# Stacking the sample tokens' high and low parts in the key and value projection

### What does this kernel compute?

```python
if li == N_A_LAYERS - 1:
    shared = (rmsnorm(x, norm_kv) @ w_kv).reshape(B, T, N_GROUPS, 2, HEADS_PER_GROUP, HEAD_DIM)
```

### What was edited?

The 64 sample tokens' high and low parts are copied next to each other into `hS`, one stationary tile of 128 columns for each of the eight contraction blocks. `hS` lies in two halves over `rstd` and `ta`/`tb`. For the sample tile, two matmuls (with the weights' high part and their low part) take the place of three. The bank's rows 0 to 63 then hold high x (high + low), and its rows 64 to 127 low x (high + low), so that the product low x low is now included. ScalarE scales rows 64 to 127 into the staging tile, and VectorE adds the scaled rows 0 to 63 to it. The tokens' square sums are made for rows 64 to 127 too, so that both halves find their scale; the square roots and reciprocals of the tokens become one instruction each where they were two, here and in the final norm.

```diff
+    at[0] = rstd_at
+    hSa = place("hSa", [P, 4, P], f32r)
+    at[0] = ta_at
+    hSb = place("hSb", [P, 4, P], f32r)
+    hS = (hSa, hSb)
...
ScalarE, std_tokens
-            nc.scalar.activation(rstdT[:, 0:4], ps[:, 6, 0:4], ACT.Sqrt, scale=1.0 / D, bias=eps[:, 0:1])
-            nc.scalar.activation(rstdT[0:SMP, 4:5], ps[0:SMP, 6, 4:5], ACT.Sqrt, scale=1.0 / D,
-                                 bias=eps[0:SMP, 0:1]).then_inc(S["stdT_ready"], 1)
+            nc.scalar.activation(rstdT[:, 0:TT], ps[:, 6, 0:TT], ACT.Sqrt, scale=1.0 / D, bias=eps[:, 0:1]
+                                 ).then_inc(S["stdT_ready"], 1)
...
ScalarE, the projection
         std_tokens("kv")
+        act.wait_ge(S["h_ready"], HB["kv"] + KD)
+        act.wait_ge(S["sq_ready"], SQ["kv"])
+        for x in range(2):
+            for src, c in ((hH, 0), (hL, SMP)):
+                nx = nc.scalar.copy(hS[x][:, :, c:c + SMP], src[:, 4 * x:4 * x + 4, 1, HALF - SMP:HALF].bitcast(f32))
+            nx.then_inc(S["hs_ready"], 1)
         for n in range(6):
             for s in range(4):
                 split_high(CB["kv"] + 4 * n + 2 + s, (s + 2) % 4, SIZE["kv"] if n < 5 or s < 2 else NEXT_SIZE["kv"])
+                if s == 3:
+                    act.wait_ge(S["pe_chunk"], CB["kv"] + 4 * n + 4)
+                    act.wait_ge(S["kv_evac"], 5 * n + 5)
+                    if n >= 2:
+                        act.wait_ge(S[f"kv_out{n % 2}"], 32 * (n // 2))
+                    nc.scalar.mul(kvst[0:SMP, n % 2, 4, :], ps[SMP:P, 4, :], rstdT[SMP:P, 4:5]).then_inc(S["kv_low"], 1)
...
VectorE, the projection
-                    for t in range(TT):
-                        r = P if t < 4 else SMP
-                        nc.vector.tensor_scalar(kvst[0:r, n % 2, t, :], ps[0:r, t, :], rstdT[0:r, t:t + 1], None,
-                                                ALU.mult).then_inc(S["kv_evac"], 1)
+                    for t in range(4):
+                        nc.vector.tensor_scalar(kvst[:, n % 2, t, :], ps[:, t, :], rstdT[:, t:t + 1], None, ALU.mult
+                                                ).then_inc(S["kv_evac"], 1)
+                    dve.wait_ge(S["kv_low"], n + 1)
+                    nc.vector.scalar_tensor_tensor(kvst[0:SMP, n % 2, 4, :], ps[0:SMP, 4, :], rstdT[0:SMP, 4:5],
+                                                   kvst[0:SMP, n % 2, 4, :], ALU.mult, ALU.add).then_inc(S["kv_evac"], 1)
...
TensorE, square_sum_tokens
+            nc.tensor.matmul(ps[SMP:P, 6, 4:TT], t_[:, SEQ:TOK], ones[:, 0:1], start=True, stop=True
+                             ).then_inc(S["ssT_done"], 1)
...
TensorE, the projection
                 for t in range(TT):
-                    r = P if t < 4 else SMP
                     if s == 0:
                         pe.wait_ge(S["kv_evac"], n * 5 + (t + 1))
+                        if t == 4:
+                            pe.wait_ge(S["hs_ready"], 2)
                     for k2 in range(2):
                         k = 2 * s + k2
-                        xh, xl = hHf[:, k, t * P:t * P + r], hLf[:, k, t * P:t * P + r]
                         a, b = wH[:, s % 2, k2 * AW:(k2 + 1) * AW], wL[:, s % 2, k2 * AW:(k2 + 1) * AW]
-                        nc.tensor.matmul(ps[0:r, t, :], xh, a, start=k == 0, stop=False)
-                        nc.tensor.matmul(ps[0:r, t, :], xh, b, start=False, stop=False)
-                        nx = nc.tensor.matmul(ps[0:r, t, :], xl, a, start=False, stop=k == KD - 1)
+                        if t < 4:
+                            xh, xl = hHf[:, k, t * P:(t + 1) * P], hLf[:, k, t * P:(t + 1) * P]
+                            nc.tensor.matmul(ps[:, t, :], xh, a, start=k == 0, stop=False)
+                            nc.tensor.matmul(ps[:, t, :], xh, b, start=False, stop=False)
+                            nx = nc.tensor.matmul(ps[:, t, :], xl, a, start=False, stop=k == KD - 1)
+                        else:
+                            both = hS[k // 4][:, k % 4, :]
+                            nc.tensor.matmul(ps[:, t, :], both, a, start=k == 0, stop=False)
+                            nx = nc.tensor.matmul(ps[:, t, :], both, b, start=False, stop=k == KD - 1)
                 nx.then_inc(S["pe_chunk"], 1)
```

More of the change, by code:

```diff
@@ L268, in trunk_program @@
     blk = place("blk", [P, 22, BLK])
+    rstd_at = at[0]
     rstd = place("rstd", [P, 2, HALF])
@@ L272, in trunk_program @@
     ones = place("ones", [P, P])
+    ta_at = at[0]
     ta = place("ta", [P, 2, HALF])
@@ L276, in trunk_program @@
     rstdT = place("rstdT", [P, 8])
+    keep = at[0]
+    at[0] = rstd_at
+    hSa = place("hSa", [P, 4, P], f32r)
+    at[0] = ta_at
+    hSb = place("hSb", [P, 4, P], f32r)
+    at[0] = keep
+    hS = (hSa, hSb)
     void = place("void", [P, 2])
@@ L416, in trunk_program @@
         c12_out silu_in px_ready
-        sq_ready ss_done std_ready ssT_done stdT_ready silu_done act_in act_h act_ready ident_ready
+        sq_ready ss_done std_ready ssT_done stdT_ready silu_done act_in act_h act_ready kv_low hs_ready ident_ready
         consts_ready par_t par_ready x_t b_mm b_ev sel_ready glu_done st_t st_ready u_ready u_t u_ev
@@ L1529, in _ @@
         dve.wait_ge(S["stdT_ready"], 1)
-        me.mark(nc.vector.reciprocal(rstdT[:, 0:4], rstdT[:, 0:4]))
-        nc.vector.reciprocal(rstdT[0:SMP, 4:5], rstdT[0:SMP, 4:5]).then_inc(S["kv_evac"], 5)
-        me.wait()
+        nc.vector.reciprocal(rstdT[:, 0:TT], rstdT[:, 0:TT]).then_inc(S["kv_evac"], 5)
         dve.wait_ge(S["kv_evac"], 5)
@@ L1685, in _ @@
         dve.wait_ge(S["stdT_ready"], 2)
-        me.mark(nc.vector.reciprocal(rstdT[:, 0:4], rstdT[:, 0:4]))
-        me.mark(nc.vector.reciprocal(rstdT[0:SMP, 4:5], rstdT[0:SMP, 4:5]))
+        me.mark(nc.vector.reciprocal(rstdT[:, 0:TT], rstdT[:, 0:TT]))
         me.wait()
-        me.wait(1)
         for t in range(TT):
@@ L1723, in square_sum_tokens @@
                 r = P if t < 4 else SMP
-                nx = nc.tensor.matmul(ps[0:r, 6, t:t + 1], t_[:, t * P:t * P + r], ones[:, 0:1], start=True, stop=True)
-            nx.then_inc(S["ssT_done"], 1)
+                nc.tensor.matmul(ps[0:r, 6, t:t + 1], t_[:, t * P:t * P + r], ones[:, 0:1], start=True, stop=True)
+            nc.tensor.matmul(ps[SMP:P, 6, 4:TT], t_[:, SEQ:TOK], ones[:, 0:1], start=True, stop=True
+                             ).then_inc(S["ssT_done"], 1)
         def in_phase(ph):
```

### What did one profiled run look like?

One profiled execution on the slowest core, in us unless ns is written; L12 is line 12 of the kernel. 1 busy time (PEld: TensorE's weight loads), 2 busy tenths in 40 slices (PEclk: granted clock), 3 DMA queues, 4 the chain that ended last, 5 costly groups with the idle time before them and its releaser, 6 DMA issues.

```text
span 2458.2 us, 41111 instructions
## 1 busy us (share of the span) xinstructions
PE 2287.1 (93%) x17414; PEld 2149.9 (87%) x17414; DVE 1695.7 (69%) x2175; ACT 840.1 (34%) x1055; POOL 227.4 (9%) x210
## 2 busy tenths in 40 slices
PE   2999999879889999999998999999999977999998
PEld 1999999877489999998777999999977767999997
DVE  6894796495789947963347974984346569956973
ACT  2442343211344423432223431442145534422431
POOL 3000001201140000011000000003001131000002
PEclk9999999999899999999999999999999988999999
DMA  3353453444334435521347542533759722323321
GB/s 110 115 169 102 128 178 96 128 122 113 76 88 147 154 93 154 160 88 53 114 123 222 171 150 84 167 113 83 205 146 280 219 69 86 92 82 92 94 75 50
DMA packets 372760, 306.61 MB, mean 125 GB/s; under 512 B 13831, under 2 KB 337423, under 8 KB 371723
## 3 DMA queue, kind: packets, MB, share of 16 engines
q1 hardware_dynamic: 367451, 237.47, 34.0%
q0 software_dynamic: 5184, 67.43, 7.9%
HBM read 285.51 MB, written 70.54 MB: 145 GB/s over the span
## 4 chain that ended last, share of the span: by engine, by line
PE 83%; DVE 10%; issue 2%; ACT 2%; SPq 1%; DMA 1%; POOL 0%; POOLq 0%; DVEq 0%
PE ps L1707 29%; PE ps L1764 13%; PE ps L1766 13%; PE ps L1765 13%; PE ps L2017 2%; PE ps L2018 2%; PE ps L2019 2%; PE ps L1899 1%; PE ps L2051 1%; DVE hlS L1248 1%; PE ps L2123 1%; PE ps L2099 1%; PE ps L2134 1%; DVE cT L1466 1%; DVE hlA L1248 1%
## 5 line engine op out<-in xcount | busy, mean ns | idle before, releaser
L942 ACT CAST hlS<-blk 128x1024 fp32r<-128x1024 f32 x176 | 183.3, 1052 | 204.7 <-PE ps L1766 172.6
L1707 PE MATMUL ps<-actH,oWB 128*128 128x288 f32 x1408 | 250.1, 296 | 0.0
L1707 PE MATMUL ps<-actH,oWA 128*128 128x288 f32 x1408 | 249.9, 296 | 0.0
L1764 PE MATMUL ps<-tE,hlS 128*128 128x288 f32 x704 | 212.2, 301 | 15.5 <-DVE hlS L1248 13.1
L1385 DVE SCALAR_TENSOR_TENSOR cs<-ps,rstd 128x576 f32<-128x576 f32 x64 | 48.5, 758 | 257.4 <-PE ps L1707 257.4
L1248 DVE TENSOR_TENSOR hlS<-blk,hlS 128x1024 fp32r<-128x1024 f32 x176 | 217.2, 1238 | 0.0
L1764 PE MATMUL ps<-tM,hlA 128*128 128x288 f32 x704 | 211.4, 300 | 0.0
L1765 PE MATMUL ps<-tE,hlS 128*128 128x288 f32 x704 | 210.3, 299 | 0.0
L1766 PE MATMUL ps<-tE,hlS 128*128 128x288 f32 x704 | 209.9, 298 | 0.0
L1707 PEld LDWEIGHTS ps<-actH,oWA 128*128 128x128 f32 x1408 | 209.2, 189 | 0.7 <-DVE cs L1310 0.2
L1707 PEld LDWEIGHTS ps<-actH,oWB 128*128 128x128 f32 x1408 | 208.8, 189 | 0.0
(11 more groups left out here) (245 smaller groups left out, 5554.6 us busy)
## 6 DMA issues: line engine op xcount, KB each, us to landing
blk<-in_ffn_w_in SPq DMA_DIRECT2D x352, 256.0 KB, 4.0
raws<-in_ffn_w_out SPq DMA_DIRECT2D x64, 704.0 KB, 4.5
out_kv_sample<-in_cache_kv_w POOLq DMA_DIRECT2D x8, 4064.0 KB, 16.2
out_kv_sample<-in_cache_kv_w POOLq DMA_DIRECT2D x8, 2016.0 KB, 8.3
wst<-in_conv_w_pw SPq DMA_DIRECT2D x24, 512.0 KB, 4.2
wst<-in_w_kv SPq DMA_DIRECT2D x24, 512.0 KB, 3.9
kc<-in_cache_kv_w SPq DMA_DIRECT2D x40, 256.0 KB, 8.1
uV<-ucat SPq DMA_DIRECT2D x80, 105.5 KB, 2.2
```

The costliest lines, as they stand in the source:

```text
L942: nc.scalar.copy(o, a).then_inc(S["f_h"], 1)
L1707: nx = nc.tensor.matmul(outs[t], a, b[:, t, :], start=start and first, stop=stop and b is xh and not first)
L1764: nc.tensor.matmul(out, wh[:, cols], TERM[what][:, p, 0], start=p == 0, stop=False)
```

### How long did it take before?

| | |
|---|---|
| median of 3 runs | 2461.33 us (2458.36 to 2463.57) |
| the profiled execution, its own time | 2460.06 us |
| its span in the trace | 2458.2 us |
| PE busy over the span | 2287.1 us (93%) |
| DVE busy / ACT busy | 1695.7 us (69%) / 840.1 us (34%) |
| share of the chain that ended last: PE / DVE | 83% / 10% |
| the projection, 1141.0 to 1312.7 us | 171.70 us |
| PE busy there | 167.19 us, 720 matmuls |
| DVE / ACT busy there | 56.22 us / 36.04 us |
| share of the DMA engines there | 0.35 |
| granted clock there | 0.99 |

### What was predicted before the run?

The prediction took TensorE to bound the projection: 10.9 us less for 48 matmuls, 0 for the rounds, 0.3 us more for casts and 0.3 us back for merged instructions, so 2461.3 - 10.9 = 2450.4 us, range 2447.0 to 2455.0 us.

### What happened to the run time?

The kernel needs nearly the same time, 0.37% less.

| | before | with the change |
|---|---|---|
| median, first timing (7 runs each) | 2461.33 us (2458.36 to 2464.46) | 2452.71 us (2449.31 to 2455.14) |
| ratio | | 0.9963, 95% interval 0.9952 to 0.9974 |
| span of the profiled execution | 2458.2 us | 2453.1 us |

The change makes the kernel faster by 0.37%: 8.6 us between the medians, and by the interval 6.4 us (0.0026 x 2461.33) to 11.8 us (0.0048 x 2461.33).

A forecast was written before the change was run, and what follows sets the result against it.

The forecast's parts named there:

- TensorE bounds the projection, and each matmul that goes is time off the end: In the projection TensorE never waits for weights, only at a round's start, so each matmul removed shortens the whole.
- 48 x 0.227 us = 10.9 us: Projection, sample tile: one of three matmuls goes in each of eight contraction blocks and six rounds, 10.9 us less.
- The 128-column weight load stays hidden behind a matmul: Projection, sample tile: the wider load takes 190 ns, under the 0.23 us between matmul starts, so it adds nothing.
- ScalarE's scaling, VectorE's addition and the copies into `hS` cost nothing in the rounds: Round ends: ScalarE done after 1.7 us, VectorE's four reads after 2.7 us; copies during first prompt tiles; counted 0.
- 0.3 us for the first unit's casts, which moved behind the last chunk: Projection's end: ScalarE makes these casts after the last chunk, where it made them 10 us earlier; 0.3 us more.
- 0.3 us back for the merged square roots and reciprocals: At the projection and in the final norm, the merged instructions save 0.3 us.
- The next feed-forward's loads would not starve it: After the projection: loads shifted by 10 us were counted at no cost; starved first units appeared only in the slower case.
- The way to a slower kernel: After the projection: late casts cost some 5 us, starved first units as much and more, giving 2467 us; chance slower 0.02.

The follow-up runs named there:

- the second timing: The full change timed again, unaltered, on one chip beside the kernel before (2460.32 us) and three experiment kernels: 2450.02 us, ratio 0.9956.

### Why was the prediction right?

The forecast was 2450.4 us, 10.9 us less than before, in a range of 2447.0 to 2455.0 us. Measured were 2452.71 us in the first timing and 2450.02 us in the second. Point by point:

- **TensorE bounds the projection, and each matmul that goes is time off the end.** This held, and it is the main cause of the outcome. With only the sample tile's third matmul left out of the kernel before, so that the sample tokens' low part is missing, the kernel took 2450.65 us; with the full change and that matmul put back, 2460.36 us, where the kernel before took 2460.32 us. Forty-eight matmuls fewer are the whole gain, within what these timings tell apart.
- **48 x 0.227 us = 10.9 us.** The projection became 10.6 us shorter (172.01 to 161.37 us from its reciprocal to the last read). With the matmul left out alone it was 10.7 us (172.01 to 161.32), 0.22 us for each one; with it put back into the full change it was 11.0 us, 0.23 us each. The price of one was right to 3%. The missing 0.3 us is spread over the rounds: by TensorE's timeline, from a round's first matmul to its last, the first round became 1.70 us shorter and the five others 1.76 to 1.80 us, where 8 x 0.227 us is 1.82 us. About 0.1 us of it is what the full change takes more than the kernel that only leaves the matmul out; the rest is open.
- **The 128-column weight load stays hidden behind a matmul.** This held. It took 188 ns where the 64-column one took 134 ns, and the matmuls started 0.23 us apart in both. The loads' busy time grew by 5.2 us between the kernel that only leaves the matmul out and the full change (121.74 to 126.91 us), TensorE's by 0.06 us. The Trainium skill, page "TensorE: Matmul & The Clock Gate", section "LDWEIGHTS (loading the stationary operand)", says that a load's time goes with its columns, at 1.2 of them per ns. The trace agrees with the slope (64 columns more take 54 ns more, by the page an estimated 53 ns), but not with the total, which by the page would be an estimated 107 ns for 128 columns and was 188 ns; the measurement decides.
- **ScalarE's scaling, VectorE's addition and the copies into `hS` cost nothing in the rounds.** The addition found its operand ready in all six rounds and took 733 ns, as the fifth read did before (733 ns). With two more such scalings on ScalarE in each round VectorE waited some 0.3 us for it in five of the six, and the whole still took 2450.01 us. The copies ran from 1146.50 to 1147.83 us, 1.3 us where some 2 us were forecast, and TensorE needed the first of them only at 1153.9 us.
- **0.3 us for the first unit's casts, which moved behind the last chunk.** This term was too high; they cost nothing. They started 11.4 us before VectorE's read of the last banks and start 0.6 us after it now, a move of 12 us where the forecast had 10. Yet from the read of the last banks to the first subtraction it was 3.30 us before and after. The two casts of hlA were done 1.1 us before VectorE came for them (1310.1 against 1311.19 us).
- **0.3 us back for the merged square roots and reciprocals.** From VectorE's last addition to x to the projection's first matmul it is now 0.1 us less (1134.18 to 1141.08 us before, 1139.95 to 1146.76 us after), and from the final norm's first matmul to the end 0.3 us less (2441.44 to 2458.2 us, and 2436.65 to 2453.1 us). Together that is 0.4 us, near the forecast, but below what the timings tell apart: the kernel with the third matmul put back has the merged instructions too, and took as long as the kernel before (2460.36 against 2460.32 us). In the forecast this term and the 0.3 us of the casts cancel.
- **The next feed-forward's loads would not starve it.** From its first subtraction to the end of the kernel it took 1142.09 us before, 1141.91 and 1141.96 us after. The way to a slower kernel, late casts and starved first units, did not appear.

What the first timing lacks, 8.6 us instead of 10.9 us, does not show in the changed part of the kernel. The executions of each kernel spread over some 6 us: of the change's seven in the first timing, three took 2454.9 to 2455.1 us and three 2449.3 to 2450.0 us. The two profiled executions of the changed kernel, 2453.1 and 2448.3 us of span, have the same projection to 0.06 us and differ by 4.9 us ahead of it. The larger losses stand where the granted clock was lower in the slower one: 0.50 and 0.76 against 1.00 from 656 to 658 and from 658 to 660 us, 0.61 and 0.53 against 1.00 from 266 to 270 us, 0.91 against 1.00 from 940 to 960 us. Runs without a trace cannot be cut at instructions, so for the median of seven this is not shown; the second timing did not repeat the shortfall. The interval of the first difference (6.4 to 11.8 us around 8.6 us) holds the forecast 10.9 us, and so does that of the second timing (7.4 to 14.3 us around 10.3 us).

### What carries over to other kernels?

Where a matmul's time goes with its moving columns and the stationary tile is half empty, two products with the same moving operand can share one pass: put the parts side by side in the stationary tile and add the halves of the bank outside of TensorE. Here it paid in full: TensorE was the engine that bounded the stretch, and VectorE had 2.7 us of reads ahead of the added one while ScalarE needed 1.8 us. It still paid in full when ScalarE was made to take 3.1 us: VectorE then waited 0.3 us for it, and soon after had 3.7 us of idle time anyway. That this idle time took up the wait is likely but was not tested by itself. When a profiled execution shows half of an expected gain, cut both traces at the same instructions first: here the missing half stood ahead of the change.

### What did the runs show of the hardware?

TensorE's clock does not fall in the same places in each execution of one kernel. After a wait of 2.4 us, which both executions of the changed kernel have at 262 to 265 us, the granted clock stayed at 1.00 in one and was 0.61 and 0.53 in the next two rows of 2 us in the other. These are near the lower of its two levels (1.2 GHz of 2.4 GHz). The Trainium skill, page "TensorE: Matmul & The Clock Gate", section "What's actually happening", says that the number of slow matmuls at the start of one kernel differs from run to run. These traces show the like in the middle of a kernel: 23 matmuls against 34 in the same 4 us. The slower of the two profiled executions (2453.1 against 2448.3 us of span) lost 6.0 us against the faster in three places with such falls (1.6, 2.9 and 1.5 us, ending at 271, 669 and 952 us) and gained some of it back elsewhere. For the executions without a trace it is not shown.

The pause at a round's start, in which TensorE waits for its first bank (4.4 us over five rounds), did not pull the clock down: around the first such pause, from 1173.9 to 1176.0 us, it was 1.00. The mean of 0.99 over the whole projection, before and after, comes from its start. For the first 3.6 us there the clock was 0.50 in both kernels and matmuls started 0.43 us apart instead of 0.23 us.
